# The fifth convolution tap of heads 1 to 3: a TensorE product or a DVE operation

### What is the reference?

```python
def centred_depthwise_conv(x, w, b):      # x: [B, S, C], w: [5, C]
    y = lax.conv_general_dilated(x, w[:, None, :], window_strides=(1,), padding=[(2, 2)], ...)
    return y + b

h = rms_norm(x, norm_pre_g)
proj = h @ w_in                            # D_MODEL 1024, S 2048
u_a, z_a, q, k, v, o, z_b, gates, g_a, g_b = split(proj)
y_a = pooling branch (u_a, z_a)
qk = silu(centred_depthwise_conv(concatenate([q, k]), conv_qk_w, conv_qk_b))
# 4 heads of 256: mLSTM over chunks of 128, forward and backward, summed
hb = mlstm(q, k, v, gates, forward) + mlstm(..., backward)
y_b = rms_norm(hb) * sigmoid(o) * silu(z_b)
merged = sigmoid(g_a) * (y_a @ w_pp) + sigmoid(g_b) * (y_b @ w_pm)
y = x + rms_norm(merged @ w_out, norm_post_g)
```

### What was edited?

For heads 1 to 3 of a sequence the C units make four products (taps 0 to 3). DVE multiplies `qkpre`, shifted by 4 columns, by the fifth tap's weight, adds the unit's PSUM bank, and writes the float32 tile `zc` in SBUF; ACT reads `zc` in place of PSUM. There is one `zc`, so DVE waits for ACT's eviction of the unit before. In the second pass the operation stands after `gst` and before `yb`. Head 0 keeps five products. For heads 1 to 3 DVE makes 16 diagonals in place of 20.

```diff
+            zc = tile(st, "zc", [512])
...
+        def taps(H):
+            return 5 if H % NH == 0 else 4
+
+        def n_ct(H, k):
+            done = (H // NH) * (NH - 1) + H % NH - 1
+            return done * 4 * NG + sum(1 for u in units[:k] if u[0] == "C")
...   TensorE, unit
-                    mm(out, [(diag[:, ci, j, :], qkpre[:, slot_of[ci], g * 512 + j:g * 512 + j + 512]) for j in range(5)]).then_inc(p_un, 1)
+                    mm(out, [(diag[:, ci, j, :], qkpre[:, slot_of[ci], g * 512 + j:g * 512 + j + 512])
+                             for j in range(taps(H))]).then_inc(p_un, 1)
...   ACT, unit
+                    if taps(H) == 4:
+                        e.wait_ge(v_ct, n_ct(H, k) + 1)
+                        src = zc[:, :]
                     act(qkt[H % 2][:, ci, g * 512:(g + 1) * 512], src, AF.Silu, bias=par[:, P_CB + cg:P_CB + cg + 1]).then_inc(a_un, 1)
...   DVE, diagonals
-                    for j in range(5):
+                    for j in range(taps(H)):
...   DVE
+            def tap(H, k):
+                kind, ci, g = units[k]
+                if kind == "C":
+                    n = H * NU + k
+                    cg = (0 if ci < 2 else 8) + (H % NH) * 2 + ci % 2
+                    e.wait_ge(p_un, n + 1)
+                    e.wait_ge(a_un, n)
+                    e.scalar_tensor_tensor(zc[:, :], qkpre[:, slot_of[ci], g * 512 + 4:g * 512 + 516], par[:, P_CW + cg * 5 + 4:P_CW + cg * 5 + 5],
+                                           ps_unit[n % 2], ALU.mult, ALU.add).then_inc(v_ct, 1)
...   DVE, pass1, last in each tile
+                    if h + 1 < NH:
+                        tap(H + 1, i)
...   DVE, pass2, between gst and y_tile
+                    if h + 1 < NH:
+                        tap(H + 1, NT + t)
```

More of the change, by code:

```diff
@@ L269, in build @@
         v_gf = sem("v_gf")
-        g_zero = sem("g_zero"); v_dg = sem("v_dg"); p_un = sem("p_un"); a_un = sem("a_un")
+        g_zero = sem("g_zero"); v_dg = sem("v_dg"); p_un = sem("p_un"); v_ct = sem("v_ct"); a_un = sem("a_un")
         p_b = sem("p_b"); a_b = sem("a_b"); p_kt = sem("p_kt"); v_kt = sem("v_kt"); v_ks = sem("v_ks")
```

### What does the profiler show before the change?

The page is one execution under the profiler, slowest core; times in us unless marked ns, Lnnn a source line. Parts: engine busy times, 40 slices in busy tenths (PEclk is TensorE's granted clock), DMA queues, the critical chain, the costliest instruction groups (busy, mean ns, idle before and its releaser), DMA issues.

```text
span 1894.1 us, 34273 instructions; the slowest of 8 cores (1881.9 to 1894.1 us)
## 1 busy us (share of the span) xinstructions
PE 1737.8 (92%) x10097; PEld 929.9 (49%) x10290; DVE 895.4 (47%) x2389; ACT 765.9 (40%) x1655; POOL 499.9 (26%) x691
## 2 busy tenths in 40 slices
PE   2789999999999999998779899999999999999975
PEld 2435565656555444443434456556565554444422
DVE  3526757667575311112761576675756642111122
ACT  3545555555443311112435555555544432111122
POOL 2201303122030123323770031221303111233155
PEclk9999999999999999999999999999999999999999
DMA  9220311104020824424762111030131082344045
GB/s 216 67 34 2 41 17 24 24 13 68 13 35 12 99 25 45 41 27 101 242 214 34 23 24 24 13 46 13 24 46 24 12 90 30 38 45 45 20 152 184
DMA packets 142497, 106.19 MB, mean 56 GB/s; under 512 B 70128, under 2 KB 129648, under 8 KB 142192
## 3 DMA queue, kind: packets, MB, share of 16 engines
q0 software_dynamic: 127920, 51.42, 23.6%
q1 hardware_dynamic: 14400, 52.57, 8.4%
HBM read 138.62 MB, written 16.78 MB: 82 GB/s over the span
## 4 chain that ended last, share of the span: by engine, by line
PE 79%; DMA 5%; DVE 5%; issue 5%; POOL 4%; ACT 1%; SPq 0%; POOLq 0%; DVEq 0%; ACTq 0%
PE ps_u L346 32%; PE ps_b L346 21%; PE ps_n L346 11%; PE ps_p L346 5%; PE ps_s L346 4%; DMA xin<-x 4%; PE ps_y L346 3%; POOL yo L1227 2%; DVE yo L1078 2%; DVE diag L865 1%; DMA wqk<-w_in 1%; PE ps_n L574 1%; PE ps_s L455 1%; PE ps_y L396 1%; POOL rso L1222 1%
## 5 line engine op out<-in xcount | busy, mean ns | idle before, releaser
L346 PE MATMUL ps_u<-xT,wqk 128*128 128x512 bf16 x984 | 237.8, 384 | 12.9 <-DMA wqk<-w_in 6.6
L346 PE MATMUL ps_b<-wog,xT 128*128 128x512 bf16 x1002 | 238.8, 379 | 1.2
L1202 POOL TENSOR_TENSOR mgT<-tA,tB 128x512 bf16<-128x512 f32 x64 | 80.9, 1264 | 324.8 <-DVE tB L1067 324.8
L1159 POOL TENSOR_SCALAR cbf<-cst,gx 128x512 bf16<-128x512 f32 x120 | 83.7, 697 | 308.8 <-DVE cst L935 283.1
L346 PE MATMUL ps_u<-qkpre,diag 128*128 128x512 bf16 x612 | 151.0, 378 | 6.4 <-ACT qkt L646 4.8
L346 PEld LDWEIGHTS ps_u<-xT,wqk 128*128 128x128 bf16 x1024 | 96.7, 99 | 111.8 <-issue 18.3
L346 PEld LDWEIGHTS ps_b<-wog,xT 128*128 128x128 bf16 x1024 | 96.8, 98 | 102.0
L674 ACT CAST qkpre<-ps_u 128x512 bf16<-128x512 f32 x128 | 74.8, 586 | 148.2 <-PE ps_u L346 146.1
L935 DVE SCALAR_TENSOR_TENSOR cst<-cst,gx,ps_p 128x512 f32<-128x512 f32 x168 | 125.5, 747 | 14.4 <-issue 3.0
L990 DVE COPY ktok<-ps_s 128x256 bf16<-128x256 bf16 x128 | 37.2, 290 | 172.0 <-PE ps_s L455 170.6
L1065 DVE SCALAR_TENSOR_TENSOR tA<-tA,ps_u 128x512 f32<-128x512 f32 x32 | 22.0, 688 | 185.2 <-ACT tA L646 185.2
(11 more groups left out here) (207 smaller groups left out, 3447.2 us busy)
## 6 DMA issues: line engine op xcount, KB each, us to landing
xin<-x SPq DMA_DIRECT2D x32, 512.0 KB, 7.3
xre<-x SPq DMA_DIRECT2D x32, 512.0 KB, 4.4
y<-yo SPq DMA_DIRECT2D x32, 512.0 KB, 2.9
wqk<-w_in POOLq DMA_DIRECT2D x16, 512.0 KB, 7.6
wog<-w_in POOLq DMA_DIRECT2D x16, 512.0 KB, 7.4
w<-w_in POOLq DMA_DIRECT2D x32, 256.0 KB, 5.3
wv<-w_in POOLq DMA_DIRECT2D x8, 512.0 KB, 6.3
wza<-w_in POOLq DMA_DIRECT2D x8, 512.0 KB, 5.7
```

What stands on the lines that cost most here:

```text
L346: ins = e.matmul(out, l, r, start=(i == 0), stop=(i == n - 1))
L1159: e.tensor_scalar(cbf[:, (t + 1) % 2, :, 0:256], cst32[:, m % 2, :, :], gxs(GS, 0, h, t + 1), 1.0, ALU.mult, ALU.mult).then_inc(g_cf, 1)
L1202: e.tensor_tensor(mgT[:, oc, g * 512:(g + 1) * 512], tA[:, k, :], tB[:, k, :], ALU.add).then_inc(g_mg, 1)
```

### How fast was the old version?

| | before |
|---|---|
| time, median of 3 runs | 1902.09 us (1900.19 to 2074.81) |
| profiled execution | 1895.54 us, span 1894.1 us |
| busy PE, DVE, ACT, POOL | 92%, 47%, 40%, 26% of the span |
| chain that ended last | PE 79%, DVE 5%, of which `diag` L865 1% |
| DVE in the second pass: `hst` L1032, `gst` L1034 | 0.48, 0.41 us each |
| ACT, one each: `qkt`, `tmp` | 687, 474 ns |
| ACT, `tgs` (two a tile), `junkh` with its accumulator read | 0.66, 0.61 us a tile |
| a run of 11 `diag` operations on the chain | 1.87 us |

### What was expected?

TensorE bounds the second pass before, DVE tiles 8 to 15 after. The terms +16, +1 to +2, perhaps -3, about +2 and -4 us sum to about +12 us: 1913 us, range 1899 to 1930.

### Faster or slower?

The edit cost 1.5% of the run time.

| | before | after |
|---|---|---|
| time, median of 4 runs each | 1901.14 us | 1927.18 us (1924.06 to 1931.3) |
| ratio, with its 95% interval | | 1.0151 [1.0133, 1.0169] |
| profiled execution | 1895.54 us, span 1894.1 us | 1927.36 us, span 1926.0 us |

The change costs 1.5%, about 29 us by the ratio (26 us between the two medians): more than twice the 12 us that were forecast.

The account below looks back on a forecast made before the run.

Parts of the forecast that it names:

- TensorE sets the pace before: Second pass of a head: TensorE busy 29.57 of 30 us; one product fewer saves 0.216 us in each of 96 units, 20.7 us.
- DVE becomes the limit in tiles 8 to 15: Second pass: two new operations make 8.5 us a pair of tiles, +0.33 us a tile, 48 tiles, +16 us.
- The last tile of a head counted as an ordinary one: Second pass, tile 15: included among the 48 tiles 8 to 15, at the same +0.33 us.
- ACT's late eviction sets the pace of tiles 0 to 3: Second pass, 24 tiles: ACT's eviction waits for DVE, giving +1 to +2 us instead of a gain.
- a circle through DVE and ACT: Second pass, tiles 0 to 3: hst, gst, new operation, qkt, square, tgs, tmp, hst take up to 4.0 us against 3.92.
- A gain of 3 us in the first pass: First pass, 24 units: DVE has time to spare, but ktok and ksc are no longer covered; perhaps -3 us.
- Head 0's first pass: Head 0's short first pass, which carries head 1's units: DVE adds about 2 us.
- Four diagonals fewer: In 6 heads, four diagonals fewer at 0.17 us each on the chain give -4 us.
- The rival, a clear loss near 1945 us: Second passes: operation 0.9 us or more, late eviction costs 0.6 us in all 72 tiles; near 1945 us; chance of slower 0.07.

### Why the prediction missed by a factor of two

**The main cause of the 1.5% (1901.14 to 1927.18 us) is DVE's own time in the second pass; the rest is paid where ACT's eviction now comes late.** In the second pass of a head DVE had 7.17 us of work in a pair of tiles that lasts 7.84 us. The tap adds two operations of 0.66 us, so DVE, not TensorE, sets the pace: 8.43 us a pair. With the operation kept at full length but nobody waiting for it, tiles 8 to 15 took 173.9 us in all, as in the changed kernel (174.2; before 162.9). With the wait kept and the operation cut to 2 columns they took 158.0. So 11 of the 29 us are DVE's own time in these tiles; another 4.0 us at the head changes and 2.4 us in head 0's first pass are DVE's own time too, as the kernel in which nobody waits for the operation pays them as well. Putting the fifth product back beside the DVE operation moved tiles 8 to 15 by 0.4 us: there the saved product buys nothing. Over the whole kernel the full operation with nobody waiting cost 13 us (1911.0 against 1898.2 us), the wait with the 2-column operation saved 7 us (1891.1), and only both together cost the 29: the rest of it needs the late eviction as well.

**TensorE sets the pace before: right.** It was busy 29.57 of 30 us. But the full value of the fifth product, 0.216 us in each of 96 convolution units, was not to be had even for nothing: with the fifth tap left out and no DVE work in its place the kernel took 1886.3 us, where the kernel before took 1898.2 us on the same chip. That is 12 us less in place of 20.7, and 3.9 of them come from the diagonals. In tiles 8 to 15 DVE's queue in the tiles with `ybT` (3.85 us) is the next limit.

**DVE becomes the limit in tiles 8 to 15: right, and near in size.** Forecast +0.33 us a tile and 8.5 us a pair; measured 8.43 us a pair, and 11.3 us over the 42 steps, 0.27 us each.

**The last tile of a head counted as an ordinary one: a step that failed.** The prediction gave it +0.33 us. The step from tile 15 to the next head's first `ktok` rose by 1.16 us, 7.0 us over 6 crossings. With DVE's operation alone, unwaited, the crossings cost 4.0 us more than before, as it stands ahead of `ybT` and `ktok`; with ACT's wait and a 2-column operation 1.9 us; the other 1.1 us need both.

**ACT's late eviction sets the pace of tiles 0 to 3: right in kind, too small.** The prediction added up a circle through DVE and ACT, from `hst` over the new operation, the eviction, `tgs` and `tmp` to the next `hst`. Forecast +1 to +2 us, from 4.0 against 3.92 us. Measured +4.4 us (95.7 against 91.3). Neither half of the change does it alone (88.2 us with the operation unwaited, 89.3 with the short one waited for). The circle of 4.0 us was right: from one `hst` to the next the four steps took 4.03 us each. What it was held against was not. A step took 3.92 us in tiles 8 to 15, but 3.80 (91.3 / 24) in tiles 0 to 4. (4.0 - 3.80) x 24 is 4.7 us, close to what was measured. In the changed kernel TensorE stood 0.51 us for `tgs`, which waits in ACT's queue behind the late eviction (timeline of the second pass of head 1, ACT and TensorE):

```profile
288.69 0.64 ACT L656 ACTIVATE tgs<-ps_b 128x256 f32<-128x256 f32 x2
289.22 0.47 ACT L656 ACTIVATE tmp<-ps_n,rr 128x256 f32<-128x256 f32 x1
...
289.47 1.89 PE L355 MATMUL ps_b<-wog,xT 128*128 128x512 bf16 x8 [0.51 <-ACT tgs L656]
```

**A gain of 3 us in the first pass: wrong, and the largest miss.** The prediction booked it because DVE has time to spare there. DVE has, but that was not the point. In heads 1 and 2 the steps of tiles 8 to 13 rose by 2.3 us. ACT works in order: its eviction waits for DVE, `cbb` and the next `vtok` stand behind it, and TensorE waits 0.57 us for `vtok`. The short operation with the wait cost 0.4 us there, the full one without the wait 0.4 us, both together 2.3. The product itself gave nothing (53.4 us with four products and no DVE operation, 53.3 before), because with the shorter unit TensorE waits 0.32 us a tile for `ksc`. The prediction named this uncovered time and booked a gain all the same. Head 0's first pass, forecast +2 us, measured +2.4, all of it DVE's own time.

**Four diagonals fewer: right.** Forecast -4 us, measured -3.9, as well in every experiment that kept four.

**The first step of head 3: not in the prediction.** TensorE's next unit there, a different kind of projection, waits until ACT has evicted the last convolution unit. Before, that was done in time; after, TensorE stood 1.82 us. This cost 0.83 us at each of the two starts of head 3, and 1.3 to 1.7 us more where the granted clock fell: 3.1 us in the median core. ACT's wait is the cause: with the wait and a 2-column operation the step cost 0.8 us more than before, with the full operation and no wait nothing.

**The rival, a clear loss near 1945 us, did not come.** It wanted an operation of 0.9 us or more and 0.6 us lost in each of 72 tiles; the operation took 0.66 us of DVE's queue, and the steps rose by 0.18 us (tiles 0 to 4) and 0.27 us (tiles 8 to 15).

The terms add up: 11.3 + 7.0 where 16 were forecast, 4.4 where 1 to 2, 2.3 where -3, 2.4 where 2, -3.9 where -4, 3.1 where nothing: 26.6 us of stage differences, and 29 in the measured ratio. The remaining 2 us are within what the waits for loads vary from core to core and run to run. The range 1899 to 1930 us did hold the time, 1927.18.

### What carries over to other kernels?

Before work moves to an engine, compare its busy time with the bottleneck's within one iteration of the stage concerned, not over the span: DVE's 47% of the span was 91% (7.17 of 7.84 us) of a tile pair. Then follow what stands behind the new wait in each in-order queue, up to the first and last iteration of a stage: an eviction made 2 us later held up casts and gates that had nothing to do with it, and those edges cost 10 of the 29 us. To separate an operation's time from the wait for it, run it once at two columns with the wait, and once at full length with nobody waiting; if the two do not add up to the whole, as in tiles 0 to 4 here, look for a circle through both engines.

### What did the runs show of the hardware?

**The clock fell on some cores after two short stops.** At the first step of head 3 in the changed kernel TensorE stood 1.01 us, worked about 1.2 us and stood 1.82 us. On core 5 the eight products that followed took 3.49 us, on core 1 1.89 us after the same stops. First TensorE's timeline on core 5, then its row on core 1, then the windows view of the same stretch on core 5, then on core 1 (the granted clock is the figure before the last two):

```profile
465.48 1.03 PE L355 MATMUL ps_b<-wv,xT 128*128 128x256 bf16 x8 [1.01 <-ACT tgs L656]
466.35 0.28 PE L465 MATMUL ps_s<-identb,qkt 128*128 128x128 bf16 x2
468.45 3.49 PE L355 MATMUL ps_u<-wqk,xT 128*128 128x512 bf16 x8 [1.82 <-ACT qkt L656]
```

```profile
468.85 1.89 PE L355 MATMUL ps_u<-wqk,xT 128*128 128x512 bf16 x8 [1.82 <-ACT qkt L656]
```

```profile
468.45:471.90 3.45, 3.45 (x10) 1.32 (x11) 0.91 (x4) 0.51 (x3) 2.83 (x4) 0.52 0.00 0
```

```profile
468.45:471.90 3.45, 3.05 (x24) 2.02 (x25) 1.31 (x4) 1.50 (x5) 2.42 (x4) 1.00 0.00 0
```

The granted clock was 0.52 on the one core (the lower of the two levels, 1.2 GHz) and 1.00 (2.4 GHz) on the other. Over the 8 cores and the 2 starts of head 3 the step was 3.4 us nine times and 4.7 to 5.1 us seven times. With the fifth product put back, where TensorE stood 0.79 and 1.82 us, it was 3.4 us twelve times and 4.9 to 5.1 us four times. With the 2-column operation, where it stood 0.41 and 1.25 us, it was 3.35 to 3.38 us in all sixteen. Why one core lost the clock and another with the same stops did not is not shown. The Trainium skill, "TensorE: Matmul & The Clock Gate", Part 1, says that the gate has just two levels, 1.2 and 2.4 GHz; the trace agrees, with 0.52 and 1.00.

**DVE read PSUM no slower than SBUF.** The full operation took 740 ns with one operand in PSUM and the other bf16 in SBUF, 746 ns with both float32 in SBUF, so place and type changed together. In both cases the next operation started 0.66 us after it started. The Trainium skill, "VectorE: DVE Perf Modes", section "The perf-mode tier table", puts `tensor_tensor`, which also reads two tensors, at its slowest rate (1x) both with float32 in SBUF and with any operand in PSUM. The 740 and 746 ns of the `scalar_tensor_tensor` here agree with equal rates.

**ACT read SBUF a little slower than PSUM.** The same SiLU eviction took 722 ns from `zc` in SBUF and 687 ns from PSUM, 35 ns apart. By the cycle table in the section "The TRN2 errata" of the Trainium skill, "VectorE: DVE Perf Modes", ScalarE's fixed part is 224 cycles from SBUF and 172 from PSUM at 1.2 GHz. The difference, 52 cycles, is an estimate of 43 ns from that page; the trace agrees in direction, with 35 ns.
